# A layer's first feed-forward: weight row spread by TensorE, weights loaded earlier, first product behind two row tiles

## The edit

The norm's weight is loaded as one 4 KB row; TensorE multiplies it with a row of ones into two banks (0 and 1), and ScalarE copies these to SBUF before its first square. The transfer of the first weights stands behind that of row tile 1, no longer behind tile 3. The order of work is new on three engines: after two turned tiles and one weight group the first product starts, and tiles 2 to 7 are turned between products. For tiles 0 to 3 the high and low parts are taken from the PSUM banks, and the copy to SBUF comes later and waits for the low part. The semaphores that the weight row borrows count one more in later waits.

```diff
 def load_gains(bd):
-    if bd > 0:
-        sp.dma_start(gb_of(bd)[:, 0, :], POST[bd].to_broadcast([P, D])).then_inc(gb_in, 16)
+    if bd == 0:
+        sp.dma_start(gain_row[:, :], PRE[0]).then_inc(gb_in, 16)
+        return
+    sp.dma_start(gb_of(bd)[:, 0, :], POST[bd].to_broadcast([P, D])).then_inc(gb_in, 16)
     sp.dma_start(gb_of(bd)[:, 1, :], PRE[bd].to_broadcast([P, D])).then_inc(gb_in, 16)
...
+load_gains(0)
 for i in range(NT):
     if i == 2:
-        load_gains(0)
-    if i == 4:
         load_weights(0, 0)
     sp.dma_start(x_first[i][:, :], x[0][tile_of(i), :]).then_inc(x_in[i], 16)
...
+gp.memset(ones_row[:, :], 1.0)
...
 def keep_h(f, i):
     act.wait_ge(turned, 48 * f + 2 * i + 2)
+    if f == 0 and i < 4:
+        act.wait_ge(xc_lo_done, X_COUNT[0][OP_B21, i])
...
 def high_pair(f, q, j):
+    if f == 0 and q == OP_B11:
+        act.wait_ge(turned, 2 * j + 2)
+        sc.activation(pair_dst(q, 0, j), bank_src(j), ACT.Copy).then_inc(xc_hi_done, 2)
+        return
...
-for i in range(4):
+act.wait_ge(gain_turned, 1)
+sc.activation(gb_of(0)[:, 1, :], two_banks(0), ACT.Copy).then_inc(gain_kept, 1)
+for i in range(2):
     square2(0, i)
-for i in range(NT):
+for i in range(2):
+    high_pair(0, OP_B11, i)
+high_w(0, 0, 0)
+square2(0, 2)
+keep_h(0, 0)
+square2(0, 3)
+high_w(0, 0, 1)
+keep_h(0, 1)
+square2(0, 4)
+for i in (2, 3):
+    high_pair(0, OP_B11, i)
+square2(0, 5)
+for i in (2, 3):
     keep_h(0, i)
-    high_pair(0, OP_B12 if i >= 4 else OP_B11, i % 4)
-    if i in (0, 2):
-        high_w(0, 0, i // 2)
-    if i > 0 and i + 3 < NT:
-        square2(0, i + 3)
+square2(0, 6)
+for i in range(4, NT):
+    keep_h(0, i)
+    high_pair(0, OP_B12, i - 4)
+    if i == 4:
+        square2(0, 7)
...
 pe.wait_ge(const_done, 1)
-for i in range(4):
+pe.wait_ge(gb_in, 16)
+for t in range(2):
+    last = mm(ps[:, t, :], ones_row[:, :], gain_row[:, half(t)], start=True, stop=True)
+last.then_inc(gain_turned, 1)
+for i in range(2):
     turn(0, i)
-for j in (0, 2):
-    for c in (C11, C21):
-        plain(0, c, j, j + 2)
-        turn(0, 4 + j + c)
+for c, j, tiles in ((C11, 0, (2, 3)), (C21, 0, (4, 5)), (C11, 2, (6,)), (C21, 2, (7,))):
+    plain(0, c, j, j + 2)
+    for i in tiles:
+        turn(0, i)
...
 def make_row(bd, i):
...
-    dve.wait_ge(gb_in, 16 * (1 + 2 * bd))
+    if bd == 0:
+        dve.wait_ge(gain_kept, 1)
+    else:
+        dve.wait_ge(gb_in, 16 * (1 + 2 * bd))
...
-for i in range(4):
+for i in range(2):
     make_row(0, i)
-for i in range(NT):
-    low_pair(0, OP_B12 if i >= 4 else OP_B11, i % 4)
-    if i in (0, 2):
-        low_w(0, 0, i // 2)
-    if i > 0 and i + 3 < NT:
-        make_row(0, i + 3)
-    if i >= 4:
-        sum_t1(0, i - 4)
-        sum_t2(0, i - 4)
+for i in range(2):
+    low_pair(0, OP_B11, i)
+low_w(0, 0, 0)
+for i in (2, 3):
+    make_row(0, i)
+low_w(0, 0, 1)
+make_row(0, 4)
+low_pair(0, OP_B11, 2)
+make_row(0, 5)
+low_pair(0, OP_B11, 3)
+for i in (6, 7):
+    make_row(0, i)
+    low_pair(0, OP_B12, i - 6)
+    sum_t1(0, i - 6)
+    sum_t2(0, i - 6)
+for j in (2, 3):
+    low_pair(0, OP_B12, j)
+    sum_t1(0, j)
+    sum_t2(0, j)
```

More of the change, by code:

```diff
@@ L219, in build_layer @@
         x_first = [at_kb(f"x_first{i}", 80 + 4 * i if i < 6 else 96 + 4 * i, [P, D]) for i in range(NT)]
+        ones_row = at_kb("ones_row", 112, [1, P])
+        gain_row = at_kb("gain_row", 113, [1, D])
         gb = {0: at_kb("gb0", 196, [P, 2, D]), 1: at_kb("gb1", 160, [P, 2, D]), 2: at_kb("gb2", 172, [P, 2, D])}
@@ L414, in pair_src, with bank_src @@
             return h_all[:, :, tile_of(i)].rearrange("p (o k) c -> p o k c", k=4)
+        def bank_src(j):
+            return two_banks(turn_bank(0, j)).rearrange("p (o k c) -> p o k c", o=2, c=P)
         def x_src(q, j):
@@ L510, in build_layer @@
         e_b_done, e_suf_done, decay_done = sem("e_b_done"), sem("e_suf_done"), sem("decay_done")
+        gain_turned, gain_kept = suf_done, e_b_done
         score_done, max_done, exp_done = sem("score_done"), sem("max_done"), sem("exp_done")
@@ L1027, in _ @@
             pool.wait_ge(b_done, 4)
-            pool.wait_ge(suf_done, 4)
+            pool.wait_ge(suf_done, 1 + 4)
             gp.memset(f32(kb[1][FOX_D:QK, :]), 1.0)
@@ L1378, in exponents @@
                 for i in range(2):
-                    act.wait_ge(suf_done, 2 * g + i + 1)
+                    act.wait_ge(suf_done, 1 + 2 * g + i + 1)
                     sc.activation(field(KD, g, i), cols4(ps[:, s_bank + i, :]), ACT.Exp).then_inc(e_suf_done, 1)
@@ L1940, in attend_fox @@
                     scores(0)
-                    pe.wait_ge(e_b_done, 8)
+                    pe.wait_ge(e_b_done, 1 + 8)
                     pe.wait_ge(e_suf_done, 4)
@@ L2173, in _ @@
             project(S_Q + 1, 0, 0)
-            pe.wait_ge(e_b_done, 4)
+            pe.wait_ge(e_b_done, 1 + 4)
             pe.wait_ge(lf_kept, 1)
@@ L2334, in low_pair @@
                 dve.wait_ge(xc_hi_done, X_COUNT[f][X_PAIRS[q == OP_B12][1], j])
-                ve.tensor_tensor(pair_dst(q, 1, j), pair_src(q, j), f32(pair_dst(q, 0, j)), ALU.subtract).then_inc(xc_lo_done, 2)
+                src = bank_src(j) if f == 0 and q == OP_B11 else pair_src(q, j)
+                ve.tensor_tensor(pair_dst(q, 1, j), src, f32(pair_dst(q, 0, j)), ALU.subtract).then_inc(xc_lo_done, 2)
             def low_x(f, q, j):
@@ L2485, in keep_decay @@
             def keep_decay(g):
-                dve.wait_ge(e_b_done, 4 * g + 4)
+                dve.wait_ge(e_b_done, 1 + 4 * g + 4)
                 src = S[:, :, QD + P * g:QD + P * g + P].rearrange("p j (n c) -> p j n c", c=GLA_C)[:, :, :, GLA_C - 1]
```

## What the kernel has to compute

```python
def rms_norm(x, g):
    y = x * lax.rsqrt(jnp.mean(x * x, axis=-1, keepdims=True) + RMS_EPS)
    return y * g

def swiglu(h, w_gate, w_up, w_down):
    return (jax.nn.silu(h @ w_gate) * (h @ w_up)) @ w_down

# x: 1024 rows of 1024, float32; w_gate and w_up: 1024 x 2816
y = swiglu(rms_norm(x, g_ff1_pre), w_ff1_gate, w_ff1_up, w_ff1_down)
x = x + 0.5 * rms_norm(y, g_ff1_post)
```

## Where the time went without the edit

| | |
|---|---|
| Time before, median of 3 (lowest to highest) | 2197.77 us (2194.29 to 2197.95) |
| The profiled execution's own time | 2197.62 us |
| Its span | 2195.9 us |
| Its mean granted TensorE clock | 0.993 |
| Busy: TensorE, VectorE, ScalarE, GpSimd | 97%, 54%, 40%, 36% |

### One profiled run, no edit

How to read it: one execution, slowest core, us unless ns; L and a number is a source line. 1 busy time by engine, 2 the same in 40 slices (tenths; PEclk the granted TensorE clock), 3 DMA queues, 4 the chain that set the end, 5 groups by cost and what they waited for, 6 DMA issues and landing times. The chain is left out here.

```text
span 2195.9 us, 27800 instructions
## 1 busy us (share of the span) xinstructions
PE 2133.6 (97%) x10672; PEld 1765.5 (80%) x10672; DVE 1181.5 (54%) x1353; ACT 880.8 (40%) x1390; POOL 788.0 (36%) x639
## 2 busy tenths in 40 slices
PE   7999999999999999999999999999999999999997
PEld 7888888888877777778777788878888888888885
DVE  7644444358684355553345555354854444446777
ACT  6433333335443544442322344243633333335444
POOL 1764646474461000000231100001184656547365
PEclk9999999999999999999999999999999999999999
DMA  4332323376453011112231252042142333339644
GB/s 144 103 127 96 132 99 115 126 282 216 142 174 103 17 27 31 31 28 70 66 96 59 74 181 62 20 146 84 39 153 96 127 103 115 115 117 334 182 130 173
DMA packets 138309, 249.06 MB, mean 113 GB/s; under 512 B 11393, under 2 KB 76946, under 8 KB 132546
## 3 DMA queue, kind: packets, MB, share of 16 engines
q1 hardware_dynamic: 138178, 247.29, 34.7%
HBM read 182.18 MB, written 62.98 MB: 112 GB/s over the span
## 5 line engine op out<-in xcount | busy, mean ns | idle before, releaser
L1720 PE MATMUL ps<-xc,wg 128*128 128x512 f32 x1176 | 457.6, 389 | 2.7 <-issue 2.7
L1721 PE MATMUL ps<-xc,wg 128*128 128x512 f32 x1176 | 457.5, 389 | 0.0
L1722 PE MATMUL ps<-xc,wg 128*128 128x512 f32 x1176 | 457.5, 389 | 0.0
L2370 DVE TENSOR_TENSOR d_op<-d_raw,d_op 128x1024 fp32r<-128x1024 f32 (+1 forms) x154 | 219.9, 1459 | 114.1 <-ACT d_op L1199 113.4
L1720 PEld LDWEIGHTS ps<-xc,wg 128*128 128x128 f32 x1176 | 220.8, 188 | 49.3 <-issue 3.5
L1722 PEld LDWEIGHTS ps<-xc,wg 128*128 128x128 f32 x1176 | 220.8, 188 | 45.7
L1721 PEld LDWEIGHTS ps<-xc,wg 128*128 128x128 f32 x1176 | 220.8, 188 | 45.7
L1731 PE MATMUL ps<-d_op 128*128 128x512 f32 x616 | 240.2, 390 | 0.5 <-DVE d_op L2370 0.5
L1732 PE MATMUL ps<-d_op 128*128 128x512 f32 x616 | 239.7, 389 | 0.0
L1733 PE MATMUL ps<-d_op 128*128 128x512 f32 x616 | 239.7, 389 | 0.0
L1199 ACT ACTIVATE d_op<-d_raw 128x1024 fp32r<-128x1024 f32 (+1 forms) x154 | 140.4, 936 | 188.8 <-DMA d_raw<-in_w_ff_down 66.8
(11 more groups left out here) (341 smaller groups left out, 4172.1 us busy)
## 6 DMA issues: line engine op xcount, KB each, us to landing
w_raw<-in_w_ff_gate SPq DMA_DIRECT2D x22, 1024.0 KB, 6.6
w_raw<-in_w_ff_up SPq DMA_DIRECT2D x22, 1024.0 KB, 5.4
hid_dram<-hid SPq DMA_DIRECT2D x22, 1024.0 KB, 4.6
sums_dram<-h_sums SPq DMA_DIRECT2D x22, 1024.0 KB, 3.9
d_raw<-in_w_ff_down SPq DMA_DIRECT2D x88, 256.0 KB, 5.1
d_raw<-sums_dram SPq DMA_DIRECT2D x88, 256.0 KB, 3.5
d_raw<-hid_dram SPq DMA_DIRECT2D x66, 256.0 KB, 5.1
raw<-in_w_mix_in SPq DMA_DIRECT2D x24, 512.0 KB, 4.0
```

What stands on the lines that cost most here:

```text
L1720: mm(acc, hi, x_hi, start=STARTS[q] and k == 0, stop=False, skip_group_check=True)
L1721: mm(acc, hi, x_lo, start=False, stop=False, skip_group_check=True)
L1722: last = mm(acc, lo, x_hi, start=False, stop=k == 3, skip_group_check=True)
L2370: op = ve.tensor_tensor(lo, src, f32(hi), ALU.subtract)
```

## Forecast, written ahead of the run

TensorE, with 97% of the span, was the bound, so the four opening products' end counts. -3.5 + 2.2 + 2.5 = +1.2, or about -0.7 at the higher clock; between them no visible change: 2198.2 us, range 2194.0 to 2202.0.

## Measured

The kernel needs nearly the same time, 0.26% more.

The changed kernel takes 2201.98 us (median of 13 runs, 2200.12 to 2205.54) against 2197.40 for the kernel before on the same chips. The ratio of runs timed beside each other is 1.0026, 95% interval 1.0018 to 1.0034 (the two medians alone give 1.0021): slower. The profiled execution took 2202.39 us, with a span of 2200.7 us, 4.8 more than before.

A forecast was written before the change was run, and what follows sets the result against it.

The forecast's parts named there:

- the cost of the order: Opening on TensorE: turns of tiles 2 and 3 behind the first product cost 2.2, waits at tiles 5 and 6 2.5.
- what should have paid for it: Start of the kernel: the first product begins at about 15.4, 3.5 us earlier, for -3.5 in the sum.
- 2.2 for the turns of tiles 2 and 3: TensorE, behind the first product: the turns of tiles 2 and 3, 1.09 each, move there and cost 2.2.
- 0.7 and 1.8 for TensorE's stands at the turns of tiles 5 and 6: TensorE waits about 0.7 at tile 5 and 1.8 at tile 6, their squares being behind other work.
- the first product 3.5 us earlier: Chain before TensorE's first product: with only two row tiles and one weight group ahead, it begins at about 15.4, 3.5 earlier.
- ready at about 5.8: Start of the chain: spread weight ready and first square starting at about 5.8, first row at about 8.0, 0.6 earlier.
- passes of 1.0 to 1.3 each: Chain before the first product: passes for two row tiles and one weight group take 1.0 to 1.3 each.
- its sum of -0.7: Opening total if the first product escapes the low clock: it gets back 1.9, so +1.2 becomes about -0.7.
- The prediction's own way to slower: New gaps keep TensorE at 1.2 GHz through two or three more product blocks, 1.9 each, for about 2203 us; slower 0.11.

## Review

### Why the prediction was wrong

**The main cause.** The loss is read at one point, called the mark: the issue of the fourth weights' transfer, behind which the distance between the two traces holds up to 413 us. It stands at 70.17 us before and at 74.51 with the change, 4.34 later. Most of that is the new order, which puts the squares of tiles 5, 6 and 7 behind ScalarE's work on turned tiles 2 and 3, which is itself behind the first product. Row 6 therefore starts at 33.91 instead of 27.04, TensorE stands for 0.80 and 1.27 at two turns, and VectorE runs with no gap from row 6 to 66.5 us. With these three squares alone moved ahead, the mark came back by 2.93 of the 4.34 us; up to about 0.35 of the 2.93 may be the clock's (an estimate), since it rose sooner in that execution and the first product ended 0.59 sooner. The second cause is the weight row's way through TensorE and ScalarE: with the broadcast transfer put back as well, 0.11 of 4.34 was left (ratio 1.0010, interval 1.0000 to 1.0021). The prediction had seen the cost of the order; it failed in what should have paid for it.

**What was right.** The prediction gave back 2.2 for the turns of tiles 2 and 3, which now follow the first product, and 0.7 and 1.8 for TensorE's stands at the turns of tiles 5 and 6. The turns of tiles 2 and 3 took 1.91 together, and the stands measured 0.80 and 1.27. It named the right place, the squares behind the high parts and copies.

**The step that failed: the first product 3.5 us earlier.** It came 0.70 earlier, 18.16 against 18.86. This term was mis-sized by 2.8, and it decides the outcome: with the prediction's own 2.2 and the measured stands, -0.7 + 2.2 + 2.1 = +3.6, close to the 3.83 by which the four opening products end later (52.23 against 48.40). Three sizes in it were off, by about 1.1, 0.8 and 0.9 in turn.
- The weight row was to be ready at about 5.8, an estimate for which no row was given, and the first row to start at 8.0. TensorE's product for it took 3.75 and the copy 1.02, so the first square began at 6.99 and the first row at 9.14, later than the 8.57 of the kernel before, not 0.6 earlier.
- With passes of 1.0 to 1.3 each, the second row follows the first at once. But both squares now wait for the copy of the weight row, one behind the other, so the second row began 2.07 after the first; before, both squares were done ahead of the weight, and both rows took 2.48 on end.
- The same price stood for the first turns. Two tiles took 4.04, and the second tile was turned 2.0 after its row was done. In the kernel before, three tiles at this place took 5.09 (10.00 to 15.09), so its trace already had a higher price than the 1.09 of its fourth tile.

**The clock.** The prediction allowed the first product to run at the 1.2 or the 2.4 GHz level, and its sum of -0.7 rested on the higher one. In the changed kernel the matmuls are 0.213 us apart until 22.6 us and 0.12 behind that, so nearly all of this product ran at the lower level. The Trainium skill (TensorE: Matmul & The Clock Gate, section "Wait — 56ns, not 53.3ns?") gives the spacing at the lower level as columns over 1.2 GHz; by it I estimate 213 ns for 256 columns. The trace agrees, though the record of the granted clock shows 1.00 for this stretch. With turns of the identity, whose result nothing reads, put in front to keep TensorE busy, the product took 2.97 and not 5.02, and 1.70 of the 4.34 came back. That overlaps with the main cause, since tiles 2 and 3 are turned behind this product, so it isn't to be added to it.

**The way it lost.** The prediction's own way to slower was that gaps keep TensorE at 1.2 GHz in two or three more blocks. That did not happen: the second product's matmuls are 0.12 apart. The loss was in the order, with the early start too small to pay for it.

**What an earlier first product is worth.** In the old order its start counts in full. With the loads of the change in that order it began at 20.34, 1.48 later than before; the higher clock gave back 1.22 in the product and the turn behind it, and the mark was 0.27 later. In the new order it bought nothing. With the broadcast transfer and the squares ahead the product began at 16.86, 2.00 earlier, and took 4.45 against 5.26, which is the clock's; still the mark was 0.11 later. The turns behind the first product, six tiles and not four, took 1.95 more of TensorE's time (5.50 against 3.55), TensorE stood for 0.38 at one of them, and VectorE worked without a gap from 30.90 us to 62.3. That VectorE's work took the rest is likely and not shown, since the run meant to test it, with row 7 moved into a gap of VectorE as well, had the clock rise more than 2 us later.

**In order on each engine.** The Trainium skill (TensorE: Matmul & The Clock Gate, section "Architectural detail: the array is 16× 32×32, not 1× 128×128") says that ScalarE and VectorE are strict first-in first-out queues. The trace agrees: the square of tile 6 needs only a tile that was loaded by 20 us, and it stood until 31.75 behind a copy before which ScalarE was idle for 2.62.

**What stays open.** The ratio of 1.0026 would be 5.7 us; the two medians differ by 4.58, and the mark explains 4.34. The ratios of the other kernels are 0.8 to 2.3 us above their marks. Their intervals hold the mark, but for the kernel with only the squares moved ahead, whose mark of 1.41 lies below the 1.8 us of its interval's lower end. Behind 450 us single executions drift, whatever the kernel: the trace with the broadcast transfer in the new order is 3.1 behind that of the kernel before up to 450 us and 9.5 behind it at 1,500 us. What of this is real was not tried. Each mark is one execution, and the first product of the new order took between 4.43 and 5.29 in them by the clock alone, where no turns were added. The earlier loading of the first weights is in every run, so what it does by itself was not tried either.

### What to carry to other kernels

When an early start moves work behind the start, follow each engine's queue past it: an instruction that is ready must not stand behind one that waits for what the start delays. Price the first instructions of a kernel by its own first ones, not by later ones of the same kind. And read a small change at a point behind which the distances stay fixed, before asking the total, and compare the clock of the two traces up to that point.

### What the runs showed of the hardware

Turns alone raised TensorE's clock. With 14 turns of the identity put ahead of the first two tiles' turns and 16 behind them, TensorE did nothing but turn from 6.06 us to 17.1; the granted clock was 0.50 from 13 to 16 us and 0.97 in the next, and the first product ran at 0.12 a matmul. The Trainium skill (TensorE: Matmul & The Clock Gate, section "Part 4: PE-mode transpose") says that the full rate doesn't engage in transposes; here it did, so the measurement decides.

The instant of the rise is not set by the kernel alone. With the same work on TensorE up to there, the clock rose at 21 to 22 us with the three squares moved ahead and at 24 to 25 us with row 7 moved as well, and the later rise put VectorE's low part of tile 4 back by 0.64. And the float32 product of one row of ones, two times 512 columns, took 3.75 in four matmuls: that is 0.94 each, where a 512-column matmul of the split products takes 0.39 at a granted clock of 1.00. At which level the first ran is not shown.
